# An output projection whose products are spread over three rounds of a recurrence, in 64x64 tiles

## The diff under test

The tiles 0 to 3 are computed in instalments. Tiles 0 and 1 get the blocks k = 0 to 4 in round 5 (7 steps in its first half, 3 in its second), and VectorE adds this partial result to `xT` in that round; tiles 2 and 3 get k = 0 to 5 in round 6 (9 and 3 steps) in the same two banks. Round 7 computes k = 0 to 6 of tiles 4 and 5 and k = 5 and 6 of tiles 0 and 1 (18 steps). All these are done as paired steps of four 64x64 products, each in its own quadrant: a step makes half the sum of two tiles, and the other halves come in a second pass with the banks exchanged. The remaining 24 products stay 128x128 and follow in a listed order. Tiles 0 to 3 are added to `xT` twice, the gate's columns are copied earlier, and the order in which tiles are closed is 0, 1, 4, 5, 6, 2, 7, 3. The slots in which steps are taken change with `LAST_FILLS`.

```diff
--- before.py
+++ after.py
@@ -47,8 +47,13 @@
-LAST_BANKS = (7, 6, 1, 2, 3, 0, 5, 4)
-LAST_FILLS = {5: [0] * 5 + [1] * 9, 6: [0] * 7 + [1] * 7, 7: [2] * 9 + [1] * 5}
+LAST_BANKS = (7, 6, 5, 4, 1, 2, 3, 0)
+LAST_ORDER = (0, 1, 4, 5, 6, 2, 7, 3)
+PART_BANKS = (7, 6)
+LAST_FILLS = {5: [0, 0] + [1] * 7 + [0] * 5, 6: [0] * 3 + [1] * 9 + [0] * 2, 7: [0, 2, 2, 2, 2] + [1] * 9 + [1]}
+CLOSING_TILES = [(6, k) for k in range(7)] + [(7, 0), (7, 1), (0, 7), (7, 2), (7, 3), (1, 7), (7, 4), (7, 5), (4, 7),
+                                              (7, 6), (5, 7), (6, 7), (2, 6), (2, 7), (7, 7), (3, 6), (3, 7)]
+FIRST_K = (5, 5, 6, 6, 0, 0, 0, 0)
@@ -369,7 +374,7 @@
-        TIL = {"o0": 0, "o1": 8}
+        TIL = {"o0": 0, "o1": 12}
@@ -874,32 +879,66 @@
-            def last_products(tiles, ks):
+            def last_weights(t):
+                return last_w[t // 2][:, :, t % 2 * P:(t % 2 + 1) * P]
+
+            def last_paired(ts, banks, ks, part):
                 for half in range(2):
-                    if half in [t // 4 for t in tiles]:
-                        pe.wait_ge(w_landed[half], 16 * (2 + 2))
-                for k in ks:
-                    for t in tiles:
+                    turn = ts if half == 0 else ts[::-1]
+                    if half:
+                        pe.wait_ge(half_done, 4 * swaps[0])
+                    for k in ks:
+                        pe.wait_ge(w_landed[ts[0] // 4], 16 * (2 + 2))
                         pe.wait_ge(mix_ready, GDN_PAIRS + k + 1)
-                        if k == 0 and t < 2:
-                            pe.wait_ge(proj_act, 20 + 6 * (RWKV_PAIRS - 1) + 2 + t)
-                        if k == KT - 1:
-                            pe.wait_ge(tile_taken, 4 + 8)
-                        m = mm(PS[:, LAST_BANKS[t], :], last_w[t // 2][:, k, t % 2 * P:(t % 2 + 1) * P], hT[:, k],
-                               k == 0, k == KT - 1)
-                        if k == KT - 1:
-                            m.then_inc(tile_out, 1)
+                        ms = []
+                        for a, h in enumerate(HALVES):
+                            for hc in HALVES:
+                                ms.append(mm(PS[hc, banks[a ^ half], :], last_weights(turn[a])[h, k, hc], hT[h, k],
+                                             half == 0 and k == ks[0], part and half == 1 and k == ks[-1]))
+                        if half == 0 and k == ks[-1]:
+                            swaps[0] += 1
+                            for m in ms:
+                                m.then_inc(half_done, 1)
+                        if part and half == 1 and k == ks[-1]:
+                            ms[1].then_inc(tile_out, 1)
+                            ms[3].then_inc(tile_out, 1)
                         yield
+
+            def first_part():
+                pe.wait_ge(proj_act, 20 + 6 * (RWKV_PAIRS - 1) + 3)
+                pe.wait_ge(v_whole, RWKV_PAIRS - 1)
+                yield from last_paired((0, 1), PART_BANKS, range(5), True)
+
+            def second_part():
+                pe.wait_ge(tile_taken, 4 + 8 + 2)
+                yield from last_paired((2, 3), PART_BANKS, range(6), True)
+
+            def last_walk():
+                yield from last_paired((4, 5), (LAST_BANKS[4], LAST_BANKS[5]), range(7), False)
+                pe.wait_ge(tile_taken, 4 + 8 + 4)
+                yield from last_paired((0, 1), (LAST_BANKS[0], LAST_BANKS[1]), (5, 6), False)
+
+            def closing_tiles():
+                for t, k in CLOSING_TILES:
+                    pe.wait_ge(w_landed[t // 4], 16 * (2 + 2))
+                    pe.wait_ge(mix_ready, GDN_PAIRS + k + 1)
+                    m = mm(PS[:, LAST_BANKS[t], :], last_weights(t)[:, k], hT[:, k], k == FIRST_K[t], k == KT - 1)
+                    if k == KT - 1:
+                        m.then_inc(tile_out, 1)
+                    yield
+
+            parts = {5: first_part(), 6: second_part(), 7: last_walk()}
             def early_last(m):
                 if m == 5:
-                    yield from last_products((0, 1), range(5))
+                    return itertools.islice(parts[5], 7)
                 if m == 6:
-                    yield from last_products((0, 1), (5,))
-                if m == 7:
-                    yield from last_products((2, 3, 4), range(6))
-                    yield from last_products(range(5), (6,))
+                    return itertools.islice(parts[6], 9)
+                return parts[7]
+
+            def late_last(m):
+                return parts.get(m, iter(()))
@@ -1218,13 +1257,9 @@
-            pairs(RWKV_PAIRS, GDN_PAIRS, True, rwkv_sums, [xr, xk, xv], rwkv_opening, early_last, lambda m: iter(()),
-                  itertools.chain(last_products((5,), range(7)), last_products((6,), range(7))))
-            for _ in last_products(range(7), (7,)):
-                pass
-            for _ in last_products((7,), range(KT)):
-                pass
-            pe.wait_ge(tile_taken, 4 + 8 + 2)
+            pairs(RWKV_PAIRS, GDN_PAIRS, True, rwkv_sums, [xr, xk, xv], rwkv_opening, early_last, late_last,
+                  closing_tiles())
+            pe.wait_ge(tile_taken, 4 + 8 + 4 + 2)
@@ -1651,12 +1686,14 @@
             def out_projection(name, idx, block, blocks):
-                do(dve.tensor_copy(gate_cols[:], modT[:, GATE[0]:GATE[0] + KT]))
+                if idx == 1:
+                    do(dve.tensor_copy(gate_cols[:], modT[:, GATE[0]:GATE[0] + KT]))
                 at = 0
                 for j in range(KT):
+                    n = LAST_ORDER[j] if idx == 3 else j
                     dve.wait_ge(tile_out, TIL[name] + j + 1)
-                    do.tell(stt(xT[:, j], PS[:, LAST_BANKS[j] if idx == 3 else j % 4, :], gate_cols[:, j:j + 1], xT[:, j], ALU.mult, ALU.add),
-                            tile_taken, TIL[name] + j + 5)
+                    do.tell(stt(xT[:, n], PS[:, LAST_BANKS[n] if idx == 3 else j % 4, :], gate_cols[:, n:n + 1], xT[:, n],
+                                ALU.mult, ALU.add), tile_taken, TIL[name] + j + 5)
                     if j >= 2:
                         square_sum(idx, j - 1)
                     while at < len(blocks) and at * 6 < len(blocks) * (j + 1):
@@ -1856,6 +1893,15 @@
             def rwkv_centre(i):
                 do.tell(tt(sq[:, 1], post, post, ALU.mult), post_sq, 4 + i * 2 + 2)
+                if i in (5, 6):
+                    first = 2 * (i - 5)
+                    if i == 5:
+                        do(dve.tensor_copy(gate_cols[:], modT[:, GATE[0]:GATE[0] + KT]))
+                    for j in range(2):
+                        t = first + j
+                        dve.wait_ge(tile_out, 8 + first + 2)
+                        do.tell(stt(xT[:, t], PS[:, PART_BANKS[j], :], gate_cols[:, t:t + 1], xT[:, t], ALU.mult, ALU.add),
+                                tile_taken, 4 + 8 + t + 1)
             def rwkv_settle(i):
                 n = i + GDN_PAIRS + 1
@@ -1897,11 +1943,11 @@
             def squares(idx, first, last):
                 for k in range(first, last):
-                    j = DOWN_TILES[k] if idx == 2 else k
+                    j = DOWN_TILES[k] if idx == 2 else LAST_ORDER[k] if idx == 3 else k
                     if idx == 2:
                         act.wait_ge(x_done, k + 1)
                     else:
-                        act.wait_ge(tile_taken, 4 + (8 if idx == 3 else 0) + k + 1)
+                        act.wait_ge(tile_taken, 4 + (8 + 4 if idx == 3 else 0) + k + 1)
                     if k >= 2:
                         act.wait_ge(sq_used, (idx - 1) * (KT - 1) + max(k - 2, 1))
                     do.tell(fn(sq[:, k % 2], xT[:, j], ACT.Square), sq_ready, (idx - 1) * KT + k + 1)
```

## The program it belongs to

```python
y = rwkv7_recurrence(r_h, decay, k_h, v_h, -kk, kk * a_h)      # 16 heads of 64, S_t of 64x64 for each
...
y = ((y - mean) * lax.rsqrt(var + RWKV_GN_EPS)).reshape(B, S, D) * ln_gain + ln_bias
y = (y + bonus) * g
return y @ w_o                                                 # 512x1024 by 1024x1024, f32
# in the caller
x = x + gate1[:, None, :] * y
h = adaln(x, shift2, scale2)                                   # needs all of x: a sum of squares over 1024
x = x + gate2[:, None, :] * squared_relu_mlp(h, w_up, w_down)
```

## Where the time went without the edit

| | before |
|---|---|
| time, median of 3 runs | 1850.87 us (1848.94 to 1859.54) |
| profiled execution, its own time | 1857.97 us |
| span of its trace | 1856.2 us |
| mean granted TensorE clock | 0.971 |
| PE (TensorE matmul) busy | 1737.2 us, 94% |
| DVE (VectorE) busy | 1151.5 us, 62% |
| ACT (ScalarE) busy | 513.9 us, 28% |
| chain of waits that ended last | PE 80%, DVE 10%, ACT 5%, DMA 3% |

### Profiler output for the unedited kernel

How to read it: one execution, slowest core, us unless ns; L and a number is a source line. 1 busy time by engine, 2 the same in 40 slices (tenths; PEclk the granted TensorE clock), 3 DMA queues, 4 the chain that set the end, 5 groups by cost and what they waited for, 6 DMA issues and landing times.

```text
span 1856.2 us, 42632 instructions
## 1 busy us (share of the span) xinstructions
PE 1737.2 (94%) x18405; PEld 1230.7 (66%) x18405; DVE 1151.5 (62%) x2042; ACT 513.9 (28%) x928; POOL 42.3 (2%) x56
## 2 busy tenths in 40 slices
PE   6988879988999999999999999999879899999998
PEld 2345455454478888888844566666554688888887
DVE  3555474655768788778573566566646675566663
ACT  2533332464032331000113444443321332310001
POOL 0000000100100000000000000000000000000000
PEclk8999989999989999999999999999989899999999
DMA  8211001201735564443302111111204143322331
GB/s 313 81 47 47 25 16 31 91 1 48 227 112 144 174 181 137 134 121 109 86 12 61 40 40 41 40 33 59 93 3 136 46 136 91 91 74 86 91 91 69
DMA packets 212822, 160.57 MB, mean 87 GB/s; under 512 B 13080, under 2 KB 200091, under 8 KB 211484
## 3 DMA queue, kind: packets, MB, share of 16 engines
q1 hardware_dynamic: 201756, 115.91, 21.8%
q0 software_dynamic: 10880, 41.95, 6.7%
HBM read 155.73 MB, written 2.10 MB: 85 GB/s over the span
## 4 chain that ended last, share of the span: by engine, by line
PE 80%; DVE 10%; ACT 5%; DMA 3%; issue 2%; SPq 0%; DVEq 0%; ACTq 0%
PE PS L534 80%; DMA arena<-in_w_mod_dram 2%; DVE arena L1276 1%; ACT arena L2159 1%; DVE arena L1403 1%; ACT hT L1925 1%; ACT arena L2173 1%; DVE arena L1417 0%; DVE arena L1407 0%; ACT arena L2232 0%; DVE rs L1649 0%; DVE arena L1410 0%; ACT rs L1895 0%; DVE arena L1499 0%; DVE soft L1612 0%
## 5 line engine op out<-in xcount | busy, mean ns | idle before, releaser
L534 PE MATMUL PS<-arena 64*64 64x64 f32 (+5 forms) x12520 | 1071.8, 312 | 74.3 <-DVE arena L1417 16.9
L534 PEld LDWEIGHTS PS<-arena 64*64 64x64 f32 (+2 forms) x12520 | 757.8, 148 | 397.6 <-issue 222.3
L534 PE MATMUL PS<-hT,arena 128*128 128x256 f32 (+3 forms) x2480 | 559.0, 480 | 11.4 <-ACT hT L1925 7.3
L534 PEld LDWEIGHTS PS<-hT,arena 128*128 128x128 f32 (+2 forms) x2480 | 352.6, 174 | 148.2 <-issue 94.9
L1706 DVE TENSOR_TENSOR arena<-arena,PS 128x256 f32<-128x256 f32 x280 | 117.8, 421 | 133.7 <-PE PS L534 128.1
L2206 ACT ACTIVATE arena<-arena 128x256 f32<-128x256 f32 x128 | 53.3, 417 | 256.2 <-DVE arena L1706 255.9
L2187 ACT ACTIVATE arena<-PS 128x256 f32<-128x256 f32 x40 | 15.4, 386 | 350.0 <-PE PS L534 350.0
L1276 DVE SCALAR_TENSOR_TENSOR arena<-arena,cond 128x256 f32<-128x256 f32 x192 | 93.1, 485 | 6.9
L1673 DVE TENSOR_TENSOR arena<-arena 128x512 f32<-128x512 f32 x64 | 44.3, 692 | 80.9 <-PE PS L534 79.4
L534 PEld LDWEIGHTS PS<-cst,arena 64*64 64x64 f32 (+2 forms) x2752 | 64.6, 137 | 12.8 <-issue 11.2
L534 PE MATMUL PS<-cst,arena 64*64 64x64 f32 (+2 forms) x2752 | 69.7, 221 | 3.3 <-issue 2.1
(11 more groups left out here) (260 smaller groups left out, 1226.6 us busy)
## 6 DMA issues: line engine op xcount, KB each, us to landing
arena<-in_w_mod_dram POOLq DMA_DIRECT2D x40, 1024.0 KB, 7.5
arena<-in_w_up_dram SPq DMA_DIRECT2D x128, 256.0 KB, 4.5
arena<-in_w_down_dram SPq DMA_DIRECT2D x128, 256.0 KB, 3.6
arena<-in_w_in_dram SPq DMA_DIRECT2D x19, 512.0 KB, 5.0
arena<-in_w_mod_dram SPq DMA_DIRECT2D x8, 1024.0 KB, 16.9
arena<-in_w_out_dram SPq DMA_DIRECT2D x4, 1024.0 KB, 6.8
arena<-in_rwkv_w_r_dram SPq DMA_DIRECT2D x8, 512.0 KB, 4.4
arena<-in_rwkv_w_k_dram SPq DMA_DIRECT2D x8, 512.0 KB, 5.7
```

Of the source, the lines that this page charges most:

```text
L534: return pe.matmul(o, l, r, start=first, stop=last)
```

## Timing with the edit

Change in run time: -0.59%.

| | before | after |
|---|---|---|
| time, median of 11 runs of each | 1856.14 us (1848.94 to 1859.54) | 1844.17 us (1838.03 to 1846.17) |
| ratio | | 0.9941, 95% interval 0.9926 to 0.9957 |
| profiled execution, span | 1856.2 us | 1842.4 us |
| PE busy, instructions | 1737.2 us, 18405 | 1726.6 us, 18645 |

The change takes 0.6% of the time, 12 us by the medians, and the spans of the two traces differ by 13.8 us. The median of before rose from 1850.87 us (3 runs) to 1856.14 us (11 runs); 26 more of its runs, taken beside the experiments, have a median of 1854.66 us.

The account below looks back on a forecast made before the run. The prediction took TensorE to bound the end of the stage. Its terms, 8.7 + 2 + 4 - 1 with round 6 at zero, gave about 14 us gained and a time of 1837 us, range 1829 to 1845 us.

Parts of the forecast that it names:

- round 5, priced at 4 us: Round 5: 7 steps instead of 10 in the first half, without bubbles and partly in idle slots, about 4 us gained.
- Round 6: priced at zero: Round 6: 12 steps instead of 2, nearly 9 us more, offset by TensorE's clock rising from 1.2 to 2.4 GHz.
- The price of 1 us for VectorE's second additions: Rounds 5 and 7: the additions fall into VectorE's waits in round 5 and may delay round 7's walk by 1 us.
- the ten products right, 8.7 us forecast: From round 7's walk on: 42 products instead of 52, ten fewer at 0.87 us each, 8.7 us gained.
- the bubbles, 2 us: Round 7's walk: bubbles of some 14 groups, 0.1 to 0.2 us each, no longer paid, about 2 us gained.

## Review

### Why the prediction was right in direction, and where its terms were wrong

The heads are walked in eight rounds, m = 0 to 7; round 5, 6 and 7 here are m = 5, 6 and 7. All lengths of rounds are from one trace of each kernel, in which a round with the same work varied by 0.5 us.

**The main cause.** Ten of the 64 products of the output projection were moved from the end, where TensorE had nothing but products left, into round 6, in which TensorE waited for VectorE, and there they cost nothing. From round 7 to the norm, 42 products instead of 52 took 8.45 us out (61.12 to 52.67 us). Round 6 did not grow but got 3.95 us shorter (34.89 to 30.94 us), as its granted clock was 1.00 where it had been 0.75. With ten of the moved products left out of the computation, the same round was 33.61 us long again at a clock of 0.80, and the whole kernel took as long as with them (0.9939 of the kernel before, against 0.9941). The 64x64 form is the smaller part: with the same schedule in 128x128 products the trace kept 9.2 of 13.55 us, and the form alone, in the old schedule, gave 3.4 us. What it saves is the bubble, the idle array time at a change between 64x64 and 128x128 tiles: the next small product came 1.05 us after a 128x128 product, and 0.86 us after a step of four 64x64 quadrants. The Trainium skill, TensorEngine Tiling (Array Packing), Key Properties, states that changing the tiling mode drains TensorE, and that tiles work independently of each other; the trace agrees by these two numbers.

**The step that failed: round 5, priced at 4 us, gained 1.15 us.** The prediction counted what the first half of the round would save, three products less at 1.05 us and seven without their bubble, and put the second half, to which the three products went, at nothing. The first half did get 2.50 us shorter. Of these, 1.62 us came from a step of the walk, between its third and fourth state update, whose clock was 1.00 from 1312 to 1316 us where it had been 0.65. That step took 6.8 to 7.8 us in the four kernels with projection work in it throughout, and 9.1 and 10.7 us in the two without; this was not in the sum. But the last five slots of the walk were now bare: TensorE was busy 0.85 of 4 us there, its clock was 0.50 behind them, and the outputs of the pair, 4.12 us of work before, took 6.33 us. The second half got 1.35 us longer, and would have got some 2.5 us longer had the trace of the kernel before not held a wait of 1.12 us there that no other trace has. With all ten steps in the first half and its last slots filled, the round was 2.42 us shorter, and the rounds behind it gave 1.05 us back. The Trainium skill, TensorE: Matmul & The Clock Gate, Part 1, describes half clock as the state that activity releases; the trace agrees with it in both rounds, 0.50 behind the bare slots here, and 1.00 in round 6 once it was filled.

**Round 6: priced at zero, gained 3.95 us.** The mechanism was right and its size was not. The prediction saw that TensorE ran there at half the clock, and set the clock's return against the nine us of added work as an even trade. TensorE idled for 8.7 us of the round before (busy 26.11 of 34.80) and for 4.2 us after (26.71 of 30.90), so about half of the added work went into waits for VectorE. Its busy time grew by only 0.6 us with 8.7 us of products added, so its other products took some 8 us less, which is more than the rest of the added work. Not all of the 3.95 us is the ten products' doing. The kernel with the old schedule and only the 64x64 form had this round 1.31 us shorter without a product more in it. And done as 128x128 products the same twelve steps made it 33.78 us, at a clock of 1.00, 1.1 us below the kernel before: near the zero of the forecast. The rest came with the form. The price of 1 us for VectorE's second additions before the last walk was about right: its first state update waits for them and begins at 1380.21, where TensorE had the product for it by 1379.55.

**The end: the ten products right, 8.7 us forecast; the bubbles, 2 us, did not come.** From round 7 to the norm 8.45 us were measured in all. At the end 21 products took 18.29 us where 26 took 22.58 us, 0.87 us each as before, and the walk with five products less was 4.6 us shorter. The further 2 us for bubbles in that walk were not gained, since the limit moved: TensorE had no gap through the whole walk before, and is now idle for 2.25 of its 24.70 us, about 1 us of it at the start behind VectorE's second additions, while VectorE, which also does sums of the modulation in it, is busy for 21.41 us. The bubbles are real, but what was saved of them became a wait. Another 0.6 us went behind the last product. The changed kernel's VectorE there (additions to the residual, L1695, and sums of squares, L1684):
```profile
1414.33 0.75 DVE L1695 SCALAR_TENSOR_TENSOR xT<-PS,gate_cols,xT 128x512 f32<-128x512 f32 x1 [2.01 <-PE PS L539]
1416.90 0.75 DVE L1695 SCALAR_TENSOR_TENSOR xT<-PS,gate_cols,xT 128x512 f32<-128x512 f32 x1 [1.82 <-PE PS L539]
1419.48 0.75 DVE L1695 SCALAR_TENSOR_TENSOR xT<-PS,gate_cols,xT 128x512 f32<-128x512 f32 x1 [1.82 <-PE PS L539]
...
1425.73 0.75 DVE L1695 SCALAR_TENSOR_TENSOR xT<-PS,gate_cols,xT 128x512 f32<-128x512 f32 x1
1426.52 0.69 DVE L1684 TENSOR_TENSOR rs<-rs,sq 128x512 f32<-128x512 f32 x1
1427.24 0.75 DVE L1695 SCALAR_TENSOR_TENSOR xT<-PS,gate_cols,xT 128x512 f32<-128x512 f32 x1
```
It waits 2.01, 1.82 and 1.82 us before the first three tiles, and then five tiles close faster than the 1.5 us that each takes on it; the last one's addition begins at 1427.24, 1.2 us after the last product, where it began 0.3 us after it before. From the last product to the first block behind the norm the changed kernel takes 6.80 us and the one before 6.21 us.

**The sum.** 14 us were forecast; the cuts of the trace give 13.55 us, the spans 13.8 us, the medians 12 us and the ratio 11 us. The sum of the trace was good by luck: 2.85 us too much in round 5 stand against 3.95 us too little in round 6, and 1.12 us of the measured sum are the odd wait of the kernel before. The time itself, 1837 us, was laid from a median of 1850.87 us in three runs for the kernel before, which stands at 1856.14 us in eleven. So 1844.17 us is 7 us above the forecast, of which 5 us are that base; against the base that the forecast used it is only 6.7 us less, not 14.

### What to carry to other kernels

Independent products moved from a saturated end into a serial stage can cost nothing there, or less by the trace, if that stage runs at half the clock for want of work: read the granted clock of the receiving stretch, and price the whole chain in it at the other level. Cut such filler into the tile shape of the work around it. Before leaving a run of slots bare, price the stage behind it at the lower clock too: here that stage's outputs took 6.33 us instead of 4.12 us. When filler is taken out of a walk, look at which engine answers it next, for the gain ends where that one is full.

### What was not expected of the hardware

The changed kernel's schedule with ten steps fewer in round 6 made that round 2.67 us longer (30.94 to 33.61 us), at a granted clock of 0.80 against 1.00. And filling the bare slots at the end of round 5's walk only moved the fall of the clock: it stayed at 1.00 through the stretch from 1332 to 1336 us, busy 1.99 us, and stood at 0.57 in the next, where TensorE was busy 3.77 of 4 us.
